# Hybrid gMLP / stick-breaking trunk: product of the gate kept in PSUM, normalisation placed between accumulations, loads of the second head pair placed ahead of a weight load

### What does this kernel compute?

```python
def chunked_gmlp(x, w_in, v_g, v_b, w_s, b_s, w_out):      # A_WIDTH 2048, 8 groups of 256
    z = gelu(x @ w_in)
    u, v = split(z, 2)
    v = layer_norm(v, v_g, v_b)
    v = v.reshape(bn, nc, 128, 8, 256)
    mixed = einsum('gts,bcsgd->bctgd', tril(w_s), v) + b_s
    gated = u * mixed.reshape(bn, s, 2048)
    return gated @ w_out

def stick_breaking_attention(x, w_qkv, w_out):             # 16 heads of 64
    z = q @ k.T / 8                                         # strictly causal
    a = sigmoid(z) * (product of 1 - sigmoid(z) over the keys between)
    return (a @ v) @ w_out
```

### What does the change do?

In the gate, the product u times mixed is written to the PSUM bank of u in place of the SBUF tile `ut`, and the high and low parts read it there; TensorE takes the wait for that bank. The mixing of items 0 and 1 follows the first u tile in place of the second, and the others follow one tile sooner (not in the first chunk). From chunk 2 on, VectorE normalises chunk c+2 after the fourth accumulation of chunk c and forms its low part after the tenth. ScalarE forms the high part of v ahead of a weight's high part. In the attention, the loads of heads 2 and 3 are issued ahead of the third unit of w_out.

```diff
@@ -746,8 +746,11 @@
             unit(U_O + 1, cols(w_bout, 1), stage_c)
             for b in range(2):
                 wait(sp, qk_out[b], 32 * (2 * D // UC) // 2)
+            for b in range(2):
+                load_qk(2 + b, b)
+                load_v(1, b)
             unit(U_O + 2, cols(w_bout, 2), stage_c)
-            with sp.Fori(1, HEADS // 2) as i:
+            with sp.Fori(2, HEADS // 2) as i:
                 for b in range(2):
                     load_qk(2 * i + b, b)
                     load_v(i, b)
@@ -1042,9 +1045,10 @@
                 for half in range(2):
                     for f in range(2):
                         j = 2 * half + f
+                        wait(pe, ch_lo, c * 4 + (AI_A + j - 3))
                         t_item((act_evac, 0), c * 4 + (FI_A + j), j, 0 if first else 1, f, half).then_inc(front_psum, 1)
 
-                        for item in (((), (), (0, 1), (2, 3)) if first else ((), (0, 1), (2,), (3,)))[j]:
+                        for item in (((), (), (0, 1), (2, 3)) if first else ((0, 1), (2,), (3,), ()))[j]:
                             mixing(c, item)
 
             def behind_mix(j):
@@ -1518,23 +1522,22 @@
 
 
             def gate_chunk(c, ab):
-                if not (isinstance(c, int) and c == 0):
-                    act.wait_ge(back_psum, s_end(c - 2, BI_A, 20, 8))
-                    hi(c * 2 + U_A, 0)
                 wait(act, vn_nat, c + 1)
                 if not (isinstance(c, int) and c == 0):
                     act.wait_ge(back_psum, mix_item(c - 1) + 4)
                 act.activation(vn[0][:], vst[:], ACT.Copy).then_inc(vn_hi, 1)
+                if not (isinstance(c, int) and c == 0):
+                    act.wait_ge(back_psum, s_end(c - 2, BI_A, 20, 8))
+                    hi(c * 2 + U_A, 0)
 
                 def gelu(j):
                     act.wait_ge(front_psum, c * 4 + (FI_A + j + 1))
-                    wait(act, ch_lo, c * 4 + (j - 3))
                     act.activation(ut[:, j, :], psum[:, j, :], ACT.Gelu).then_inc(act_evac, 1)
 
                 def gated_hi(j):
                     act.wait_ge(back_evac, mix_item(c) + (j + 1))
                     act.wait_ge(back_psum, s_end(c - 2, BI_A, 20, 8))
-                    act.activation(a_buf[ab][0][:, j % 2, (j // 2) * HALF:(j // 2 + 1) * HALF], ut[:, j, :],
+                    act.activation(a_buf[ab][0][:, j % 2, (j // 2) * HALF:(j // 2 + 1) * HALF], psum[:, j, :],
                                    ACT.Copy).then_inc(ch_hi, 1)
 
                 gelu(0)
@@ -1802,25 +1805,34 @@
                 return dve.tensor_tensor(dst, src, dst, ALU.add)
 
 
-            def gate_chunk(c, ab):
+            def normalise(c):
                 dve.wait_ge(v_in, c * 16 + 16)
                 for t in range(NT):
                     ins = dve.tensor_scalar(vst[:, t, :], vst[:, t, :], mv[:, t, 0:1], v_rs[:, t:t + 1],
                                             ALU.subtract, ALU.mult)
                 ins.then_inc(vn_nat, 1)
 
+            def gains(c):
                 wait(dve, gate, c * 8)
                 for f in range(2):
                     dve.scalar_tensor_tensor(bb[:, f, :], rs_bc[:, bass.ds(c * P, P)], vb_c[:, bass.ds(c * 2 + f, 1)],
                                              bs_bc[:, bass.ds(c * P, P)], ALU.mult, ALU.add).then_inc(bb_set, 1)
+
+            def low_part(c):
                 dve.wait_ge(vn_hi, c + 1)
                 dve.tensor_tensor(vn[1][:], vst[:], vn[0][:].bitcast(F32), ALU.subtract).then_inc(vn_lo, 1)
+
+            def gate_chunk(c, ab):
+                if isinstance(c, int) and c < 2:
+                    normalise(c)
+                    gains(c)
+                    low_part(c)
                 dve.wait_ge(bb_set, c * 2 + 2)
 
                 def gated_lo(j):
                     dve.wait_ge(ch_hi, c * 4 + (j + 1))
                     dst = (slice(None), j % 2, slice((j // 2) * HALF, (j // 2 + 1) * HALF))
-                    dve.tensor_tensor(a_buf[ab][1][dst], ut[:, j, :], a_buf[ab][0][dst].bitcast(F32),
+                    dve.tensor_tensor(a_buf[ab][1][dst], psum[:, j, :], a_buf[ab][0][dst].bitcast(F32),
                                       ALU.subtract).then_inc(ch_lo, 1)
 
                 for j in range(4):
@@ -1838,7 +1850,8 @@
                     dve.scalar_tensor_tensor(mixed[:, :, 0], mixed[:, :, 0], v_gain, mix_lo[:],
                                              ALU.mult, ALU.add).then_inc(gate, 1)
                     dve.wait_ge(gate, c * 8 + (2 * j + 2))
-                    dve.tensor_tensor(u, mixed[:, :, 0], u, ALU.mult).then_inc(back_evac, 1)
+                    dve.tensor_tensor(psum[:, j, :].rearrange("p (t n) -> p t n", t=4), mixed[:, :, 0], u,
+                                      ALU.mult).then_inc(back_evac, 1)
                     if j:
                         gated_lo(j - 1)
                 gated_lo(3)
@@ -1846,6 +1859,11 @@
             def s_part(c, bi0, per, extra, copy):
                 for j in range(16):
                     accumulate(copy, c * per + (bi0 + extra + j), j, per).then_inc(back_evac, 1)
+                    if j == 3:
+                        normalise(c + 2)
+                        gains(c + 2)
+                    if j == 9:
+                        low_part(c + 2)
 
             def gate_step(i):
                 first = isinstance(i, int) and i == 0
```

### Where does the old version spend its time?

The page is one execution under the profiler, slowest core; times in us unless marked ns, Lnnn a source line. Parts: engine busy times, 40 slices in busy tenths (PEclk is TensorE's granted clock), DMA queues, the critical chain, the costliest instruction groups (busy, mean ns, idle before and its releaser), DMA issues.

```text
span 2758.8 us, 35462 instructions
## 1 busy us (share of the span) xinstructions
PE 2549.0 (92%) x13100; PEld 2155.2 (78%) x13100; DVE 1535.4 (56%) x1959; ACT 1029.6 (37%) x1507; POOL 1116.4 (40%) x716
## 2 busy tenths in 40 slices
PE   7999999897999989999899968888997999989997
PEld 7997777776888868887898856667796888868886
DVE  3215666659655567777411134555338655577775
ACT  4223112125444433334212146767425444333332
POOL 2221221225555555555222143444235555465554
PEclk9999999999999999999999989999999999999999
DMA  5222112122444464353223624444113444464443
GB/s 161 92 91 92 62 46 77 61 84 96 164 149 149 140 226 165 131 188 121 98 92 148 202 87 112 100 100 97 54 54 100 167 150 156 145 234 142 150 161 122
DMA packets 180417, 342.56 MB, mean 124 GB/s; under 512 B 12224, under 2 KB 95168, under 8 KB 178240
## 3 DMA queue, kind: packets, MB, share of 16 engines
q1 hardware_dynamic: 173632, 311.47, 34.8%
q10 hardware_dynamic: 6656, 29.36, 2.6%
HBM read 235.95 MB, written 104.86 MB: 124 GB/s over the span
## 4 chain that ended last, share of the span: by engine, by line
PE 77%; DVE 9%; issue 5%; ACT 4%; POOL 2%; DMA 2%; SPq 0%; DVEq 0%; ACTq 0%; POOLq 0%
PE psum L1113 21%; PE psum L1156 20%; PE psum L931 13%; PE psum L918 9%; PE psum L942 5%; PE psum L1244 3%; DVE stick L2066 2%; PE psum L1214 2%; PE psum L1231 2%; DVE vst L1808 2%; ACT psum L1611 1%; PE psum L1035 1%; ACT brk L1605 1%; POOL rw_lo L875 1%; DVE acc L1688 1%
## 5 line engine op out<-in xcount | busy, mean ns | idle before, releaser
L1156 PE MATMUL psum<-rw_hi,ra_hi 128*128 128x512 f32 x896 | 353.4, 394 | 17.9 <-POOL rw_lo L875 9.4
L788 POOL TENSOR_TENSOR w_lo<-stage,w_hi 128x1024 fp32r<-128x1024 f32 x56 | 137.3, 2473 | 531.2 <-ACT w_hi L1301 531.2
L1156 PE MATMUL psum<-rw_lo,ra_hi 128*128 128x512 f32 x896 | 351.9, 393 | 0.0
L1156 PE MATMUL psum<-rw_hi,ra_lo 128*128 128x512 f32 x896 | 351.6, 392 | 0.0
L875 POOL TENSOR_TENSOR rw_lo<-blk,rw_hi 128x512 fp32r<-128x512 f32 x160 | 238.9, 1524 | 196.9 <-ACT rw_hi L1442 196.9
L2066 DVE TENSOR_TENSOR_SCAN stick<-psum,brk 128x128 f32<-128x128 f32 (+7 forms) x128 | 173.4, 1356 | 172.6 <-ACT psum L1611 171.1
L891 POOL TENSOR_TENSOR brk<-brk,stick 128x128 f32<-128x128 f32 (+7 forms) x128 | 153.4, 1207 | 234.1 <-DVE stick L2066 220.5
L1437 ACT ACTIVATE ra_hi<-a_raw 128x2048 fp32r<-128x2048 f32 x56 | 107.3, 1917 | 358.0 <-PE psum L1156 266.8
L1953 DVE TENSOR_TENSOR ra_lo<-a_raw,ra_hi 128x512 fp32r<-128x512 f32 x224 | 229.0, 1031 | 19.8 <-ACT ra_hi L1437 19.8
L931 PE MATMUL psum<-w_hi,hT_hi 128*128 128x256 f32 x768 | 220.1, 287 | 1.4 <-DVE hT_lo L2073 1.4
L931 PE MATMUL psum<-w_lo,hT_hi 128*128 128x256 f32 x768 | 218.9, 285 | 0.0
(11 more groups left out here) (225 smaller groups left out, 6453.3 us busy)
## 6 DMA issues: line engine op xcount, KB each, us to landing
a_raw<-a_forms SPq DMA_DIRECT2D x56, 1024.0 KB, 6.5
a_forms<-a_out SPq DMA_DIRECT2D x64, 512.0 KB, 3.1
blk<-mlp_w_in SPq DMA_DIRECT2D x32, 1024.0 KB, 5.4
a_forms<-a_out SPq DMA_DIRECT2D x32, 768.0 KB, 3.3
stage<-a_w_in_in SPq DMA_DIRECT2D x16, 1024.0 KB, 5.4
stage<-mlp_w_in SPq DMA_DIRECT2D x16, 1024.0 KB, 6.0
raw<-mlp_w_in SPq DMA_DIRECT2D x32, 512.0 KB, 5.8
x_res<-xt SPq DMA_DIRECT2D x24, 512.0 KB, 4.9
```

Source lines behind the costliest of these rows:

```text
L788: pool.tensor_tensor(w[b][1][:, c], raw[:, c], w[b][0][:, c].bitcast(F32), ALU.subtract).then_inc(unit_ready, 1)
L1156: mm = pe.matmul(psum[:, down_bank(n, tp), :], ring_a[n % 3][sa][:, k, tp * P:(tp + 1) * P], ring_w[n % 3][sw][:, k, :], start=(p in (1, 2 ...
```

### What were the times without the change?

| | |
|---|---|
| median of 3 executions | 2761.81 us (2760.59 to 2764.52) |
| the profiled execution's own time | 2760.58 us |
| its span | 2758.8 us |
| TensorE matmul busy | 2549.0 us, 92% |
| VectorE busy | 1535.4 us, 56% |
| ScalarE busy | 1029.6 us, 37% |
| GpSimd busy | 1116.4 us, 40% |
| chain of waits, TensorE / VectorE / issue | 77% / 9% / 5% |
| one gate chunk, 460.8 to 513.1 us | 52.30 us, TensorE busy 48.05 |

### Faster or slower?

The edit saved 1.3% of the run time.

The changed kernel takes 2724.9 us (median of four runs, 2723.14 to 2726.36) against 2761.93 us before: ratio 0.9865, 95% interval 0.9853 to 0.9878. The profiled execution of after took 2723.14 us, with a span of 2721.4 us.

The account below looks back on a forecast made before the run. The prediction took TensorE to bound both gate and attention. It summed 12 us gained in the gate and 10 us in the attention to 22 us, so 2740 us, with 2731 to 2751 us as the range.

Parts of the forecast that it names:

- the sum of the gate: Gate: 16.2 + 6.9 - 11 - 3, plus 3 us where the last chunk feeds the boundary: 12 us gained.
- The wait for the first accumulation: Gate, fifth tile of down: about 2.7 us of TensorE idling per chunk goes with the product in PSUM, 16.2 us.
- I expect 1.8 us of new wait in each of six chunks, 11 us.: Gate, down: normalising chunk c+2 and the gains hold up the accumulations, costing TensorE 11 us.
- the 6.9 us of waits that it ends: Gate, ahead of the mixing of chunks 2 to 7: normalising between accumulations ends TensorE's wait, 6.9 us gained.
- Chunk 1 would lose 2 to 5 us to the sooner mixing: Gate, chunk 1: normalised late, mixing one u tile sooner, so its wait grows 2 to 5 us; 3 put down.
- The boundary.: End of the gate: 3 us gained where the last chunk feeds the boundary.
- The heads' loads, 10 us.: Attention, head 2's keys: earlier loads end the wait about 12 us sooner, GpSimd's backlog holds transposes, 10 us gained.

### Why was the prediction wrong?

The direction and both places were right; the size was not: 22 us were forecast and 37 measured. The main cause of the measured gain is that the gated product left SBUF. Alone, that part made the kernel 27 us faster (2733.2 us against 2760.4, ratio 0.9904) and ended the gate 28.7 us sooner, as much as the whole change did. The low part of the product had two SBUF operands and could not run beside GpSimd's weight split: two of them took 5.48 us before and 1.45 us after, beside the same split. It is the operand and not the order: with this part alone the low parts still started 0.18 us behind the split and took 1.45 us. The Trainium skill, "SBUF — State Buffer", section "Who interferes with whom", says that a VectorE instruction with two SBUF inputs contends with a GpSimd instruction that reads SBUF, and that one with at most one SBUF input, outside the 2-port modes, does not. This case's traces agree, 5.48 against 1.45 us.

The step that failed is the sum of the gate, 12 us for 28.7. Three of its terms were mis-sized, two to one side and one to the other, so that the total came nearer than the terms did.

- **The wait for the first accumulation: 16.2 us would go.** It went, but it was worth more. With the gated product in PSUM alone the kernel gained 27 us. The sum had left out the 3.0 us that the first of seven downs waited, and had read as 2.7 us in every chunk what was 2.95 to 2.98 us in six downs and 1.3 us in the last. And waits were counted at their length alone. In the kernel before, the granted clock fell behind four of these six waits: those stretches took 49.5 to 49.6 us of matmul time at a mean clock of 0.97, the other two 48.0 us at 1.00. That is 6.3 us which no row of waits shows; with the 3.0 us gone and the wait of 1.15 us ahead of the mixing left, the clock stayed at 1.00.
- **Two parts remove the same wait.** With the product put back in SBUF in the changed kernel the wait returned with only 1.0 us a chunk, the gate ended 6.8 us later and the kernel took 2730.4 us, 5.5 us more. The product in PSUM removes the wait wholly, the rest of the change two thirds of it: the first low part then starts 0.11 to 0.18 us ahead of the split and runs through, where it had started 0.14 to 0.24 us behind and was held. Who starts first decides who is held, these two traces show. The same section of the Trainium skill ("SBUF — State Buffer", "Who interferes with whom") says so too: "Issue order, not op shape, decides who blocks."
- **"I expect 1.8 us of new wait in each of six chunks, 11 us."** This is the term furthest off. By the forecast's own figures, 4 us and 0.6 us for the gains against 4 us that the three spare banks cover, 0.6 us would be left; it names nothing for the rest of the 1.8. And even that didn't come. Normalising chunk c+2 between accumulations cost TensorE no wait in any of these chunks. The accumulations began 4.2 us after the last u tile (473.57 against 469.37), four were done in 2.66 us, and the eight operations took 3.40 us with 0.60 for the gains, 4.0 us together. Three tiles of down take TensorE 4.1 us (1.36 each), so the fifth accumulation, at 479.99 us, came about when TensorE needed its bank again. Against the 6.9 us of waits that it ends, the forecast made this part a loss of 4 us. Together with ScalarE's new order it is a gain of 16 us: 2723.9 us without the two and 2708.1 with them, both with the product in PSUM, the early loads and the mixing in its old place.
- **Chunk 1 would lose 2 to 5 us to the sooner mixing, less what the earlier high part gives back; 3 us were put down.** Against the kernel before, the loss looks small: TensorE starts the down behind it 1.7 us later (276.27 against 274.53). But that hides a gain and a larger loss. With ScalarE's high part ahead of the weight's, GpSimd's split starts later (252.75 against 247.49), the normalisation of chunk 1 took 2.67 us in place of 6.82 and the mixing was ready 4.1 us sooner; and the sooner mixing took it all. With the mixing moved back to its old place and all else kept, the kernel took 2708.1 us, 17 us faster than the changed one; moved back in chunk 1 alone, 2713.9 us, 11 us faster. There TensorE sat idle for 6.9 us in place of 1.5 and ran the 16 matmuls behind it at half clock, 3.8 us for 2.2. I had asked what the move costs against the kernel before, not what it costs within the new one.
- **The boundary.** The forecast added 3 us for the last chunk; 2.0 came, and the stages between gate and attention gave back about 5.
- **The heads' loads, 10 us.** Right: 12 us of TensorE's wait were to go and 2 to come back through GpSimd. The wait fell from 15.8 to 3.5 us, the waits for GpSimd's `brk` grew by 2.3 us, and undoing this part alone cost 8.1 us by the medians and 10.4 us by the profiles' spans.

By parts, then: product in PSUM about 27 us; the heads' loads 8 to 10 us; normalisation between accumulations with ScalarE's new order 16 us; sooner mixing a loss of 17 us. They add up to some 35 us, where 37 were measured. The parts come from three series between which the same kernel before moved by 5 us (2760.4 to 2765.8), and a part's worth can depend on which others are in. What stays open: how the 16 us divide between the normalisation and ScalarE's order, which were only undone together; whether the clock of 0.97 came from the 3.0 us wait alone or from it and the 1.15 us together, and why it came in four stretches of six; and why the boundary into the MLP ran at a lower clock after the change.

### What carries over to other kernels?

When VectorE is late beside GpSimd work, look first at which operands lie in SBUF: moving one of them to a PSUM bank that is free anyway can remove a wait without changing the order of anything. Measure each part of a combined change against the new kernel with that part undone, not against the old kernel: here the sooner mixing cost 17 us and the whole was still 37 us faster. Move work on TensorE sooner only where its input is sure to be there; in the one chunk where it wasn't, a longer wait was paid for twice, in idle time and in clock.

### What did the hardware show that was not expected?

- A lead of 0.2 us decides over 2 us: with all operands in SBUF, two low parts took 5.48 us when GpSimd's split had started 0.23 us before them, and 3.49 us when the first of them started 0.18 us before the split. The split then took 5.55 us; with one operand in PSUM it took 4.78.
- Behind 6.93 us without a matmul, TensorE's granted clock was 0.50, the lower of its two levels, for the next 3.8 us; behind 1.50 us it stayed at 1.00.
- A wait of 3.0 us can cost more than its length. The kernel before had one of 2.95 to 2.98 us in each of six downs, and behind four of them the clock fell, which cost 1.5 us of matmul time each. With waits of 1.0 us there (the product back in SBUF) it stayed at 1.00.
